# One inference step of a hybrid encoder: one tile's load requests and the joined stores on ScalarE's queue, a new order of the query heads, half of the key copies on ScalarE, and other goals for attention

### What does this kernel compute?

```python
n = rms_norm(x, g_mix)
u, gate_b, gate_c, cq, ckv_raw, kr_raw, a_conv, a_mla = split_in(n @ w_in)
y_sc, new_buf = short_conv(gate_c * u, conv_buf, w_conv)
y_a = (gate_b * y_sc) @ w_conv_out
q = (rms_norm(cq, g_q) @ w_uq).reshape(Bn, T, N_HEADS, QK_NOPE + QK_ROPE)
q = jnp.concatenate([q[..., :QK_NOPE], rope(q[..., QK_NOPE:], pos)], axis=-1)
ckv = rms_norm(ckv_raw, g_kv)
kr = rope(kr_raw, pos)
k, v = mla_keys_values(...past and new latents..., w_ukv)
o = chunk-causal softmax attention, 16 heads, chunks of 64
y_b = o.reshape(Bn, T, N_HEADS * V_HEAD) @ w_mla_out
x = x + (jax.nn.sigmoid(a_conv) * y_a + jax.nn.sigmoid(a_mla) * y_b) @ w_mix_out
x = x + memory_attend(rms_norm(x, g_mem_q), mem_k, mem_v, w_qm, w_om)
hm = rms_norm(x, g_mlp)
x = x + jnp.square(jax.nn.relu(hm @ w_up)) @ w_down
y = rms_norm_final(x)
```

### What does the change do?

The planner puts each group of rotary queries ahead of four pairs of the other queries, where all rotary queries came after all eight pairs; the latents' stores follow the first half. ScalarE copies the keys of odd pairs out of PSUM, VectorE those of even pairs. The cumulative goals for attention blocks in the latent stage go from 800 to 930 at its end, and in the dense stage from 900 to 1240 for tile 0, with smaller steps after. The store of the joined query weights and the loads of the first four panels are placed after the first quarter of the "join outputs" steps, where they stood ahead of all of them. The 72 panel loads of tile 0, its loads of n and of the residual, and both joined stores are issued by ScalarE; the attention loads, and all later tiles' loads, stay with SyncE.

```diff
--- before.py
+++ after.py
@@ -172,6 +172,9 @@
 
 ALL_PANELS = [(t,) + n for t in range(NT) for n in tile_panels(t)]
 PANEL_NO = {n: k for k, n in enumerate(ALL_PANELS)}
+
+
+FIRST = len(tile_panels(0))
 
 
 def slot_of(k):
@@ -348,11 +351,12 @@
         return mq
 
     def queries(it, n, mq):
-        for pr in range(8):
-            P.add(('query', it, n, pr, take('c'), mq), pe=0.87 if n > 64 else 0.2)
-        P.add(('store latents', it, n))
         for i in range(2):
             P.add(('rotary query', it, n, i, take('c', 2), take('r', 4), mq), pe=1.73 if n > 64 else 0.3)
+            for pr in range(4 * i, 4 * i + 4):
+                P.add(('query', it, n, pr, take('c'), mq), pe=0.87 if n > 64 else 0.2)
+            if i == 0:
+                P.add(('store latents', it, n))
 
     P.add(('first loads',))
     P.add(('load x', 0))
@@ -366,7 +370,7 @@
     for it in list(range(NT)) + ['s']:
         n = 64 if it == 's' else 512
         if it != 's' and it >= 1:
-            goal = min(lim(it), (0, 40, 110, 230, 360, 500, 650, 800)[it])
+            goal = min(lim(it), (0, 50, 140, 270, 420, 580, 750, 930)[it])
             P.rate = max(0.0, (goal - P.att.n) / 33.0)
         if it == 's':
             P.rate = 3.0
@@ -441,12 +445,13 @@
         for ii in range(2):
             for hp in range(2):
                 P.add(('join queries', p, ii, hp, take('c')), pe=0.45, act=0.3)
-    P.add(('store joined', 'qk'))
-    for k in range(4):
-        P.add(('load panel', k))
     for p in range(4):
         for h in range(4):
             P.add(('join outputs', p, h, take('c')), pe=0.45, act=0.3)
+        if p == 0:
+            P.add(('store joined', 'qk'))
+            for k in range(4):
+                P.add(('load panel', k))
     P.add(('store joined', 'vo'))
 
 
@@ -468,7 +473,7 @@
             P.add(('load panel', k + NR))
         load_o()
 
-    goals = [900, 1140, 1370, 1600, 1820, 2040, 2250, 2306]
+    goals = [1240, 1420, 1590, 1760, 1930, 2100, 2260, 2306]
     for t in range(NT):
         ks = ('p', 's') if t == NT - 1 else ('p',)
         pend['t'] = t
@@ -663,7 +668,7 @@
                        'dve_set', 'dve_conv', 'pool_sum', 'pool_out', 'pool_halo')
         slot_sems = (['x%d' % i for i in range(4)] + ['xf%d' % i for i in range(4)] + ['tabf0', 'tabf1'] + ['once%d' % i for i in range(24)] + ['tab%d' % i for i in range(2)]
                      + ['nst', 'ckvst', 'krst', 'qrst', 'vst0', 'vst1', 'nld', 'old', 'xc0', 'xc1', 'yst0', 'yst1']
-                     + ['qnst', 'knst']
+                     + ['qnst', 'knst', 'nldf', 'xcf0', 'xcf1'] + ['wf%d' % i for i in range(NR)]
                      + ['wm%d' % i for i in range(8)] + ['cv%d' % i for i in range(CV_RING)]
                      + ['w%d' % i for i in range(NR)] + ['ost%d' % i for i in range(2)]
                      + ['ka%d' % i for i in range(3)] + ['va%d' % i for i in range(2)] + ['qa%d' % i for i in range(2)])
@@ -891,16 +896,18 @@
                     for kc in range(4):
                         L.matmul(bank(cb)[:, 0:n], w_uq[:, kc, pr * 128:(pr + 1) * 128], CQ[:, kc, 0:n], kc == 0, kc == 3)
                     L.then_inc('pe_head', ('mm', cb))
+                    if pr == 7:
+                        L.same(('queries mm', it), ('mm', cb))
                 elif kind == 'rotary query':
                     _, it, n, i, cb, r, mq = st
+                    L.wait_ge('cq', it, 3)
+                    L.wait_ge('w_uq')
                     for b in range(2):
                         take(cb + b)
                         for kc in range(4):
                             L.matmul(bank(cb + b)[:, 0:n], w_uq[:, kc, 1024 + (2 * b + i) * 128:1152 + (2 * b + i) * 128],
                                      CQ[:, kc, 0:n], kc == 0, kc == 3)
                         L.then_inc('pe_head', ('mm', cb + b))
-                    if i == 1:
-                        L.same(('queries mm', it), ('mm', cb + 1))
                 elif kind == 'key':
                     _, it, pr, cb = st
                     L.wait_ge('ckb', it)
@@ -1152,6 +1159,39 @@
                         L.dma(TQ[:, :, :].rearrange("p a b -> p (a b)"), tq_h[it]).lands('tab0', ('tables', it, 0))
                         L.wait_ge('kr parts', it - 1)
                         L.dma(TK[64:96, :, :].rearrange("p a b -> p (a b)"), tk_h[it]).lands('tab1', ('tables', it, 1))
+                elif kind == 'load panel' and st[1] < FIRST:
+                    k = st[1]
+                    name = ALL_PANELS[k][1:]
+                    if k >= NR:
+                        L.wait_ge('panel done', k - NR)
+                    elif slot_of(k) >= 8:
+                        L.wait_ge('joined stored', 'qk')
+                    elif 2 <= slot_of(k) < 6:
+                        L.wait_ge('joined stored', 'vo')
+                    else:
+                        L.wait_ge('memory panel done', 12 + (slot_of(k) - 6) % 8)
+                    if name in JOINED:
+                        L.wait_ge('joined stored', name[0])
+                    else:
+                        L.wait_ge('converted', SCRATCH[name])
+                    L.dma(WR[slot_of(k)][:, :], wsc[SCRATCH[name]]).lands('wf%d' % slot_of(k), ('panel', k))
+                elif kind == 'load n' and st[1] == 0:
+                    L.wait_ge('latents mm', 7)
+                    L.wait_ge('n stored', 7)
+                    L.dma(nT[:, :, :].rearrange("p c t -> p (c t)"), nsc[0]).lands('nldf', ('n loaded', 0))
+                elif kind == 'load residual' and st[1] == 0:
+                    L.wait_ge('joined stored', 'vo')
+                    L.wait_ge('memory stored', 'v')
+                    for i in range(2):
+                        L.dma(X['p'][:, 4 * i:4 * i + 4, :].rearrange("p c t -> p (c t)"), x_p[0][:, 2048 * i:2048 * (i + 1)])
+                        L.lands('xcf%d' % i, ('residual', 0, i))
+                elif kind == 'store joined':
+                    which = st[1]
+                    L.wait_ge('joined a', which)
+                    L.wait_ge('joined b', which)
+                    for i in range(4):
+                        L.dma(wsc[SCRATCH[which, i]], JST[which][:, i].rearrange("p a b -> p (a b)"))
+                        L.lands('once17' if which == 'qk' else 'once18', ('joined stored', which))
                 elif kind == 'store rows':
                     _, it, n = st
                     if it != 's':
@@ -1176,6 +1216,7 @@
                     L.lands('qrst', ('qr stored', it))
                 elif kind == 'store keys':
                     it = st[1]
+                    L.wait_ge('kn', it, 6)
                     L.wait_ge('kn', it, 7)
                     L.dma(kn.rearrange("a p t -> p a t")[:, :, it * 512:(it + 1) * 512], KNS[:, :, :])
                     L.lands('knst', ('kn stored', it))
@@ -1199,6 +1240,12 @@
                             L.wait_ge('y', t, k, i)
                             L.dma(y_p[t][:, 2048 * i:2048 * (i + 1)], X['p'][:, 4 * i:4 * i + 4, :].rearrange("p c t -> p (c t)"))
                             L.lands('yst%d' % i, ('y stored', t, k, i))
+                elif kind == 'key' and st[2] % 2 == 1:
+                    _, it, pr, cb = st
+                    L.wait_ge('mm', cb)
+                    if it >= 1:
+                        L.wait_ge('kn stored', it - 1)
+                    L.copy(KNS[:, pr, :], bank(cb)[:, :]).then_inc('act_out', ('kn', it, pr), ('c free', cb))
                 elif kind == 'square whole':
                     _, what, it, c, m, n, before = st
                     if what == 'x':
@@ -1452,7 +1499,7 @@
                     L.then_inc('dve_out', ('qr parts', it, i), ('c free', cb + 1))
                     if i == 1:
                         L.same(('tables free', it), ('qr parts', it, i))
-                elif kind == 'key':
+                elif kind == 'key' and st[2] % 2 == 0:
                     _, it, pr, cb = st
                     L.wait_ge('mm', cb)
                     if it >= 1:
@@ -1817,40 +1864,26 @@
                     L.wait_ge('memory out', which, 7)
                     L.dma(nmk_p if which == 'k' else nmv_p, MO[which][:, :, :].rearrange("p c t -> p (c t)"))
                     L.lands('once15' if which == 'k' else 'once16', ('memory stored', which))
-                elif kind == 'store joined':
-                    which = st[1]
-                    L.wait_ge('joined a', which)
-                    L.wait_ge('joined b', which)
-                    for i in range(4):
-                        L.dma(wsc[SCRATCH[which, i]], JST[which][:, i].rearrange("p a b -> p (a b)"))
-                        L.lands('once17' if which == 'qk' else 'once18', ('joined stored', which))
                 elif kind == 'second loads':
                     L.wait_ge('halo', 'p')
                     L.wait_ge('oTs')
                     L.dma(HALO['s'][:].rearrange("p a b -> p (a b)"), cconv_h).lands('once19', ('halo', 's'))
-                elif kind == 'load panel':
```

(14 more changed lines are left out.)

### What did one profiled run look like?

One profiled execution on the slowest core, in us unless ns is written; L12 is line 12 of the kernel. 1 busy time (PEld: TensorE's weight loads), 2 busy tenths in 40 slices (PEclk: granted clock), 3 DMA queues, 4 the chain that ended last, 5 costly groups with the idle time before them and its releaser, 6 DMA issues.

```text
span 3848.7 us, 60084 instructions; the slowest of 8 cores (3811.2 to 3848.7 us)
## 1 busy us (share of the span) xinstructions
PE 3328.0 (86%) x23343; PEld 1652.3 (43%) x23733; DVE 1091.2 (28%) x1920; ACT 1840.3 (48%) x3663; POOL 738.9 (19%) x845
## 2 busy tenths in 40 slices
PE   6467777585889999999999999999999999988897
PEld 2233334352444444444444444544444444444443
DVE  3345454131131133132213221231222032122251
ACT  3245656462456355445645553554456445535231
POOL 2111212000112202211220132022112201320232
PEclk9788989797999999999999999999999999999998
DMA  9778778579954454455345443544544454351351
GB/s 193 171 169 182 174 169 186 110 161 180 178 171 130 134 183 147 139 178 168 124 138 176 148 134 128 189 147 135 180 162 128 137 179 134 127 173 67 110 170 64
DMA packets 206602, 584.37 MB, mean 152 GB/s; under 512 B 23996, under 2 KB 103036, under 8 KB 195396
## 3 DMA queue, kind: packets, MB, share of 16 engines
q1 hardware_dynamic: 163008, 440.14, 36.5%
q0 software_dynamic: 6352, 52.45, 10.2%
q10 hardware_dynamic: 36960, 87.92, 7.1%
HBM read 558.26 MB, written 113.40 MB: 175 GB/s over the span
## 4 chain that ended last, share of the span: by engine, by line
PE 73%; DMA 8%; ACT 7%; DVE 6%; issue 3%; ACTq 1%; POOL 1%; another core or an unknown queue 1%; SPq 1%; DVEq 0%; POOLq 0%
PE psD L119 57%; PE psS L119 9%; PE psA L119 7%; ACT PT L122 5%; DMA Vb<-vs 2%; DMA Kb<-kn 1%; ACTq L146 1%; DVE xc L137 1%; DMA wsc<-jv 1%; ACT rs L122 1%; DMA vs<-vt 1%; DMA Qb<-qr 1%; DVE tmp L131 1%; DMA ks<-ckr 1%; ACT tmp L122 1%
## 5 line engine op out<-in xcount | busy, mean ns | idle before, releaser
L122 ACT ACTIVATE PT<-psS 128x512 bf16<-128x512 f32 (+3 forms) x2304 | 1158.2, 569 | 880.8 <-PE psS L119 704.5
L119 PE MATMUL psS<-Qb,Kb 96*128 96x512 bf16 (+4 forms) x2304 | 818.0, 375 | 74.7 <-DMA Qb<-qr 49.7
L119 PE MATMUL psD<-hid,wr 128*128 128x512 bf16 x3472 | 795.9, 382 | 18.5 <-issue 3.0
L119 PE MATMUL psA<-Vb,PT 128*128 128x65 bf16 x8448 | 649.9, 197 | 184.0 <-ACT PT L122 141.9
L119 PEld LDWEIGHTS psA<-Vb,PT 128*128 128x128 bf16 x8448 | 495.9, 99 | 648.6 <-ACT PT L122 330.0
L119 PE MATMUL psD<-h,wr 128*128 128x512 bf16 x2970 | 706.0, 382 | 11.5 <-DVE h L137 2.5
L119 PE MATMUL psD<-nT,wr 128*128 128x512 bf16 x2462 | 609.9, 391 | 51.0 <-POOL sb L131 21.7
L119 PEld LDWEIGHTS psD<-hid,wr 128*128 128x128 bf16 x3584 | 338.9, 98 | 394.3 <-issue 17.7
L122 ACT ACTIVATE tmp<-psD 128x512 f32<-128x512 f32 x464 | 253.9, 558 | 412.9 <-PE psD L119 392.5
L119 PEld LDWEIGHTS psD<-h,wr 128*128 128x128 bf16 x3072 | 283.3, 98 | 310.4 <-issue 9.9
L119 PEld LDWEIGHTS psD<-nT,wr 128*128 128x128 bf16 x2560 | 237.0, 100 | 276.2 <-issue 51.2
(11 more groups left out here) (148 smaller groups left out, 2204.8 us busy)
## 6 DMA issues: line engine op xcount, KB each, us to landing
wr<-wsc SPq DMA_DIRECT2D x586, 512.0 KB, 4.2
wsc<-wpan POOLq DMA_DIRECT2D x74, 512.0 KB, 15.5
xc<-x_p SPq DMA_DIRECT2D x16, 1024.0 KB, 7.8
y_p<-xc ACTq DMA_DIRECT2D x16, 1024.0 KB, 5.3
xa<-x_p ACTq DMA_DIRECT2D x28, 512.0 KB, 16.6
vs<-vt ACTq DMA_DIRECT2D x8, 1040.0 KB, 6.4
Vb<-vs SPq DMA_DIRECT2D x8, 1040.0 KB, 7.8
nsc<-nT ACTq DMA_DIRECT2D x8, 1024.0 KB, 16.3
```

The costliest lines, as they stand in the source:

```text
L119: return self.issue(self.eng.matmul(out, lhsT=lhsT, rhs=rhs, start=start, stop=stop, **k))
L122: return self.issue(self.eng.activation(out=out, in_=in_, func=func, bias=bias, scale=scale))
```

### What were the times without the change?

| | |
|---|---|
| median of 3 executions | 3846.36 us |
| the profiled execution, its time | 3850.2 us |
| its span on the slowest core (core 6) | 3848.7 us |
| PE busy | 3328.0 us, 86% of the span |
| ACT (ScalarE) busy | 1840.3 us, 48% |
| DVE (VectorE) busy | 1091.2 us, 28% |
| exponential PT<-psS, 2,304 times | 569 ns each |
| copy of a pair's keys knst<-psD on DVE, 64 times | 691 ns each (median) |
| panel load wr<-wsc on SyncE's queue, 586 times | 512.0 KB each, 4.2 us to landing (median) |
| last conversion of a panel issued | at 1040.0 us |

### What was expected?

PE idle in the latent stage (142 us), DMA transfers from 840 to 1110 us, then PE in the dense tiles were taken as bounds. 23 + 20 + 5 = 48 us less, 8 taken back, leaves 40: 3806 us, range 3755 to 3862.

### Faster or slower?

Run time went up by 1.6%.

The kernel became slower. The comparison of its executions with those of the kernel before gives a ratio of 1.0156, with a 95% interval of 1.0112 to 1.0199: some 60 us on 3846. Some executions of either kernel show a lower granted clock on cores 0 to 3, on cores 4 to 7 or on both, and take longer; the times compared here are from executions without that (3905.11 and 3907.03 us for the kernel after), and those of a "typical core" are medians of four cores that kept their clock. The profile after (4088.35 us) is read on core 3 (clock 0.941), and the kernel before on core 3 too (0.945).

The account below looks back on a forecast made before the run.

Parts of the forecast that it names:

- the forecast's three gains: Attention blocks moved into the latent stage 23 us, key copies 20 us, the rotary queries' new order 5 us: 48 us less.
- The rotary queries' new order: 5 us saved: Latent stage: rotary query groups placed ahead of four pairs of other queries were counted to save 5 us.
- The goals move 130 attention blocks into the latent stage, 23 us saved: 45 us of PE work leave the dense stage for latent-stage idle time; half counted lost, 23 us gained.
- Blocks moved from later tiles into tile 0 only change places: nothing: Dense stage: attention blocks moved from later tiles into tile 0 were counted to gain or cost nothing.
- 20 us of the wait for key copies saved: PE waited 34.3 us for DVE's key copies; with odd pairs on ACT, 20 us of it saved.
- The requests: plus or minus 20 us, counted 0: Stretch before tile 0: ACT stands instead of SyncE, but bytes stay the same and DMA bounds it; worth ±20 us, counted 0.
- the other side: ACT stands at each panel's wait, PE's banks and exponentials with it; 83 us of idle grow to 150, time about 3875 us.
- counted at 25 us that PE hardly sees: Issuing the 72 requests was to cost ACT about 25 us, with hardly any effect on PE.
- 8 us taken back by the full DMA engines in front of tile 0: Full DMA engines before tile 0 were to take back 8 us of the 48 us gain, leaving 40 us.

### Why was the prediction wrong?

The forecast was 3806 us, 40 us faster; the kernel came out some 60 us slower, at 1.0156 times the kernel before. The main cause is the new order of the rotary and other queries: put alone into the kernel before, it made it 1.0103 times as long, some 40 us. The second is the 72 panel loads on ScalarE's queue: with the request changes alone the kernel took 1.0077 times as long, some 30 us, and with only 12 of the 72 loads there 1.0006. The parts come to more than the whole, 40, 30 and perhaps 12 us for the goals against some 60. The dense stage shows part of this: the requests alone lengthened it by 20 us and the goals alone by 17, the whole change by some 18. None of the forecast's three gains came.

- **The rotary queries' new order: 5 us saved.** This step failed most, and in sign. The order of PE's and VectorE's work was looked at, and not what hangs on it. GpSimd sends four conversion requests (512 KB written each, from twice as much read) right after its last rotary sum. With the rotary group earlier, they went out ahead of the next head pair's loads instead of 3 to 5 us behind them, and in the third of the eight tiles of the first stage (the latent stage) that pair's query loads took 24 to 28 us to land instead of 4 to 8. PE's waits for attention loads in the second to fourth tile went from 32.3 to 63.5 us. With the old order and only the conversion requests moved earlier, the third tile grew from 82.4 to 105.0 us and the kernel by some 17 us. That shows the collision as a cause. Holding the conversions back in the new order gave back 18 us at the last tile's start and about 20 of the 41 us on a typical core (the median of four), by few executions. So the collision is some half of the cost; in the rest, 10 us fall in the fifth to seventh tile, and its cause stays open.
- **The goals move 130 attention blocks into the latent stage, 23 us saved.** The premise was wrong. The goals were read as counts that are reached; they are only targets. The kernel before had placed 452 blocks by the end of that stage, not 800, and with the new goals alone it still placed 452. The planner's limit on ScalarE's backlog decides there, not the goal. The number of scores in that stretch of the trace would have told.
- **Blocks moved from later tiles into tile 0 only change places: nothing.** With the new goals alone the first dense tile got some 250 more blocks, and a typical core (the median of four) took 3848 us against 3837: some 12 us of cost, by few executions, with 17 us in the dense stage.
- **20 us of the wait for key copies saved.** The wait stayed: 33.7 us after 34.3, and half of the key copies on ScalarE alone made 1.001, with an interval that reaches to 11 us saved and not to 20. The 34 us were one wait of 6 us per tile, for VectorE to finish 5.39 us of normalized rows before its first key copy, and the first key stayed with VectorE. The row had said "6 times, longest 6.2 us", and eight slow copies would have shown as many short waits.
- **The requests: plus or minus 20 us, counted 0.** What was named for the other side came, ScalarE standing and TensorE with it, but not at the panels' waits: the requests themselves held it. The 72 requests were counted at 25 us that PE hardly sees, 0.35 us each. Put alone into the kernel before, they took 50 to 62 us: with the DMA engines full, two groups of two and three requests held ScalarE for 11.8 us each on one core, and TensorE waited 10.4 and 10.8 us for its exponentials. The stand before the joined stores, 17 us on one core, does not show in the kernel's time. The trace before could have told: there SyncE's requests for the same 72 panels took 85 to 143 us, and one of them 25 to 45 us on each core.
- **8 us taken back by the full DMA engines in front of tile 0.** There was no gain for them to take back, and no run shows this term.

### What carries over to other kernels?

Before moving work between engines in an ordered plan, look at what else each engine issues behind the moved step: here a rotary sum that ended a few us sooner against TensorE's steps let large transfers out ahead of small urgent ones. Do not put a stream of load requests on an engine that others wait for while the DMA engines are near full; here the 12 that fill the ring did no harm that was measured, and the 60 behind them cost some 30 us. A wait's count and longest member say what kind it is, and a planner's goal is checked against the counts in the trace before it is reckoned with.

### What did the runs show of the hardware?

A DMA request can hold the engine that sends it for far longer than its usual 0.33 us: with the request changes alone, one panel load's request on ScalarE took 10.9 us on core 0 with no semaphore to wait for, while the DMA engines were 91% busy (876 to 893 us), and the longest on any core took 18.3 us. On SyncE, in the kernel before, one took 43.7 us on core 0, though the conversion that it needs had landed long before (at 214 us).

Small loads that share the DMA engines with conversions wait out of proportion to their size: 32 KB query loads took 24 to 28 us to land behind a burst of four conversions, and 2 to 3 us some 20 us before it. The queues' shares on core 7 from 205 to 256 us with the new head order alone (q0 is GpSimd's, q1 SyncE's; packets, MB, share of 16 engines' time):

```profile
q0 software_dynamic: 192, 3.15, 50.7%
q10 hardware_dynamic: 960, 2.70, 22.3%
q1 hardware_dynamic: 1616, 1.58, 14.3%
```

One q0 packet takes 0.507 x 16 x 51 / 192 = 2.2 us of an engine, one q1 packet 0.143 x 16 x 51 / 1616 = 0.07 us. The Trainium skill's page "DMA: Bandwidth & Descriptors", section "Queues, rings and completion order", says that each DMA engine goes round its queues packet by packet. By that rule, if the profile's packets are those of the page, a 0.07 us packet of an attention load can stand behind a 2.2 us packet of a conversion time after time, and the trace agrees as far as its Qb loads go: 27 us to landing in that stretch. No run here shows the turns of the queues themselves. Its section "Issuing engines are not separate DMA queues" says that requests of ScalarE, SyncE and GpSimd end on the same 16 engines. The trace agrees: moved to ScalarE's queue, the panels met full engines as before (91% busy from 876 to 893 us, and 90 to 93% in the kernel before from 840 to 1110), and the engine that stood still was another.
